# Two-layer streaming encoder on eight cores: first third of the frames ahead, attention by frames with the division behind the value product, and projection blocks between the attention units

### What is the reference?

```python
for i in range(DEPTH):            # layer 0: convolution module, layer 1: attention
    h = modulate(rmsnorm(x, g_norm[i, 0]), sh1, sc1)
    m = conformer_conv(h) if i == 0 else swa_attention(h)   # each ends in a projection (w_out, w_o)
    x = x + ga1 * rmsnorm(m, g_norm[i, 1])
    h = modulate(rmsnorm(x, g_norm[i, 2]), sh2, sc2)
    g, v = split(h @ w_up)
    f = (gelu(causal_dwconv3(g)) * v) @ w_down
    x = x + ga2 * rmsnorm(f, g_norm[i, 3])

# swa_attention: 32 heads of 64, 4 key/value heads, chunks of 64 queries with 192 keys
s = einsum('bnqhgd,bnkhd->bnhgqk', qb, kb) * ATTN_SCALE + bias   # masked where not valid
mx = max(max(s), sink)
p = exp(s - mx)
p = p / (sum(p) + exp(sink - mx))
o = einsum('bnhgqk,bnkhd->bnqhgd', p, vb)
return o @ w_o
```

### What does the change do?

At each edge all blocks of tile 0 are now computed first, and those of tiles 1 and 2 come behind them while tile 0's steps run; the weights of these blocks are loaded a second time (16 of `w_out`, 15 pieces of the first `w_down`, 16 of `w_o`). Six pairs of modulation blocks, where there were three, stand behind the down blocks of all three tiles. The units of attention run by chunk of frames instead of by pair of heads. The 13 query blocks of tile 2 (weights loaded again) and then the 16 `w_o` blocks of tile 0 are computed in parts between the units, each over two units. The probabilities are no longer divided: they are transposed as they are, the value product gives queries by features for two units in one bank, VectorE divides that by the sums, and TensorE turns it back. VectorE takes the copies of the transposes of every second unit. Scores have two PSUM banks instead of four. `edge_plan` orders the steps of the edges anew, so that tile 2's "r" steps can stand between tile 1's.

```diff
 NSTEP = 76
+A_OF = (16, 48, 76)
+FILLB = 6
+AHEAD = 11
...
-        if i < 13:
+        if i < AHEAD - 1:
             return self.mods_down(layer, i)
-        return self.mods_down(layer, 13) + self.mods_down(layer, 14) + self.mods_down(layer, 15) if i == 13 else []
+        return [x for k in range(AHEAD - 1, NCH) for x in self.mods_down(layer, k)] if i == AHEAD - 1 else []
...
-        for i in range(NCH):
-            L.append((("out", i), self.w_out[i], 2048))
+        for again in range(2):
+            for i in range(NCH):
+                L.append((("out", again, i), self.w_out[i], 2048))
...
-                for i in range(NCH):
-                    L.append((("o", i), self.w_o[i], 2048))
+                for i in range(3, NCH):
+                    L.append((("q2", i), self.w_q[i], 2048))
+                for again in range(2):
+                    for i in range(NCH):
+                        L.append((("o", again, i), self.w_o[i], 2048))
...
+            def down(i, again):
+                for p, (c0, c1) in enumerate(PIECES):
+                    L.append((("down", layer, again, i, p), self.w_down[layer, i, :, c0 * 128:c1 * 128], (c1 - c0) * 128))
             for i in range(NCH):
-                for p, (c0, c1) in enumerate(PIECES):
-                    L.append((("down", layer, i, p), self.w_down[layer, i, :, c0 * 128:c1 * 128], (c1 - c0) * 128))
+                down(i, 0)
                 mod(self.after_down(layer, i))
+            if layer == 0:
+                for i in range(AHEAD, NCH):
+                    down(i, 1)
...
-        for e, base, rows, nl, first in (("e1", 30, 16, 7, "up"), ("e2", 30, 44, 2, "kvq"), ("e3", BASE1, 16, 7, "up")):
+        for e, base, rows, first in (("e1", 30, 16, "up"), ("e2", 30, 44, "kvq"), ("e3", BASE1, 16, "up")):
             tl = tiles_from(base)
-            last = range(NCH - nl, NCH)
-            slots = [("L", i, t) for t in (1, 2) for i in last]
-            cost = [(pe_us(rows, tl[t][1] - tl[t][0]), 0.0) for t in (1, 2) for i in last]
-            opens = [0, nl, 2 * nl]
+            if e == "e1":
+                order = [(i, t) for t in (1, 2) for i in range(7)] + [(i, t) for i in (7, 8) for t in (1, 2)]
+                order += [(i, t) for t in (1, 2) for i in range(9, NCH)]
+                opens = [7, len(order) - 7, len(order)]
+            elif e == "e2":
+                order = [(i, t) for i in range(AHEAD, 14) for t in (1, 2)] + [(i, t) for t in (1, 2) for i in (14, 15)]
+                opens = [0, len(order) - 2, len(order)]
+            else:
+                order = [(i, t) for i in range(9) for t in (1, 2)] + [(i, t) for t in (1, 2) for i in range(9, NCH)]
+                opens = [0, len(order) - 7, len(order)]
+            slots = [("L", i, t) for i, t in order]
+            cost = [(pe_us(rows + 1, tl[t][1] - tl[t][0]), 0.0) for i, t in order]
...
-        half, f = divmod(u, 2)
-        p, job = divmod(half, 19)
-        kvh = 2 * p + f
+        job, kvh = divmod(u, 4)
+        p, f = divmod(kvh, 2)
...
+    def filler(self, n):
+
+
+        if n < NCH - 3:
+            return "Q", 3 + n, 2
+        return ("O", n - (NCH - 3), 0) if n < 2 * NCH - 3 else None
 
     def up_order(self):
...
+        ln_stats(0, range(NCH), 0)
+        ln_stats(1, range(NCH), 1)
+        h.wait_ge(*S["zz"](("z", NCH - 1, 0)))
+        for i in range(NCH):
             proj("out", "out", i, 0, 30, self.Z)
+            ln_stats(2, [i], MODB)
...
-        for i in range(14):
+        for i in range(AHEAD):
             for t in range(3):
                 down(0, i, t, 30)
             if i == 0:
                 h.wait_ge(*S["modv"](("evac", 1, 0, 48)))
             mod(self.after_down(0, i))
-        for i in (14, 15):
+        for i in range(AHEAD, NCH):
             down(0, i, 0, 30)
...
-            for t in range(3):
+            for t in range(2):
                 queries(i, t)
...
-                h.wait_ge(*ev(("q", NCH - 1, 2)))
+                h.wait_ge(*ev(("q", NCH - 1, 1)))
                 h.wait_ge(*S["bt"]("mask"))
                 h.wait_ge(*S["d_ak"]("vsc"))
+            if u == A_OF[1]:
+                h.wait_ge(*ev(("q", NCH - 1, 2)))
...
-                    bi = take(("s", u, b // 2), (S["sb"], (u, "add", b // 2)), (u % 2) * 2 + b // 2)
+                    bi = take(("s", u, b // 2), (S["sb"], (u, "add", b // 2)), b // 2)
...
+            bi = take(("t", u), self.turned(u), 2 + u % 2)
             T = PS[bi][:, :].bitcast(BF16)
             k0, k1, _ = g["vb"]
-            h.wait_ge(*S["nrm"](u))
...
+        def weighted(q):
+            bank = PS[take(("pv", q), (S["ob"], q), 4)]
+            for u in (2 * q, 2 * q + 1):
+                g = self.unit(u)
+                rows, v, (k0, k1, m) = g["rows"], slice(64 * g["kvh"], 64 * g["kvh"] + 64), g["vb"]
+                va = self.VT[:, g["va"][2], v] if g["va"] else self.VSC[:, g["s"], v]
+                sig, at = self.turned(u)
+                h.wait_ge(*sig(at))
+                for b in range(g["nb"]):
+                    out, cols = bank[0:rows, 256 * g["f"] + 64 * b:256 * g["f"] + 64 * b + 64], slice(b * rows, (b + 1) * rows)
+                    h.matmul(out, lhsT=self.PTA[u % 4][:, cols], rhs=va, start=True, stop=False)
+                    x = h.matmul(out, lhsT=self.PTB[u % 4][k0:k1, cols], rhs=self.VT[k0:k1, m, v], start=False, stop=True)
+            x.then_inc(*mm.up(("pv", q)))
+
+        def back(q):
+            g = self.unit(2 * q)
+            rows = g["rows"]
+            bank = PS[take(("back", q), (S["ov"], q), 7)][:, :].bitcast(BF16)
+            h.wait_ge(*S["ob"](q))
+            for b in range(g["nb"]):
+                x = h.transpose(bank[:, b * rows:(b + 1) * rows], self.OB[q % 2][0:rows, b, :], self.IDB[0:rows, 0:rows])
+            x.then_inc(*mm.up(("back", q)))
+
+        def fill(k):
+            n, half = divmod(k, 2)
+            blk = self.filler(n)
+            if not blk:
+                return
+            kind, i, t = blk
+            a, b = tiles_from(BASE1)[t]
+            key = ("q" if kind == "Q" else "o", i, t)
+            if kind == "O" and i == 0 and half == 0:
+                h.wait_ge(*S["ov"](A_OF[0] // 2 - 1))
+            wk, wt = weight(("q2", i) if kind == "Q" else ("o", 0, i))
+            if half == 0:
+                take(key, (ev if kind == "Q" else S["sq"], key), FILLB)
+            for c in range(6) if half == 0 else range(6, NCH):
+                x = h.matmul(PS[FILLB][:, 0:b - a], lhsT=wt[:, c, :], rhs=rows_in(self.H, t, BASE1, c), start=(c == 0),
+                             stop=(c == NCH - 1))
+            if half:
+                x.then_inc(*mm.up(key))
+                self.notes["last", wk] = key
+                if kind == "O":
+                    late.append(("o", i, t, b - a))
+
+        scores(0)
+        for k in range(NSTEP + 9):
             if 0 <= k - 2 < NSTEP:
                 turn(k - 2)
-            if k >= 3:
-                weighted(k - 3)
+            if k % 2 == 0 and 0 <= k - 6 < NSTEP:
+                weighted((k - 6) // 2)
+            if k % 2 == 0 and 0 <= k - 8 < NSTEP:
+                back((k - 8) // 2)
+            if k + 1 < NSTEP:
+                scores(k + 1)
+            if k % 2 == 0:
+                late_stat()
+            fill(k)
-        h.wait_ge(*S["ov"](NSTEP - 1))
-        for i in range(9):
-            for t in range(3):
-                proj("o", "o", i, t, BASE1, self.H)
-        for i in range(9, NCH):
-            proj("o", "o", i, 0, BASE1, self.H)
+        h.wait_ge(*S["ov"](NSTEP // 2 - 1))
...
+        for k in range(NSTEP + 3):
+            blk = self.filler(k // 2 - 1) if k % 2 == 0 and k else None
+            if blk and blk[0] == "Q":
+                kvq(blk)
+            elif blk:
+                evac_proj("o", blk[1], blk[2], BASE1, self.Z, 0.0)
+            if 0 <= k - 1 < NSTEP:
+                softmax(k - 1)
+            if k % 2 and 0 <= k - 3 < NSTEP:
+                turned(k - 3)
+        n = edge("e3", "o", 2, 3, lambda s: evac_proj("o", s[1], s[2], BASE1, self.Z, 0.0), 1)
...
+        def turned(u):
+            g = self.unit(u)
+            n, (k0, k1, _) = g["rows"] * g["nb"], g["vb"]
+            T = PS[2 + u % 2][:, :].bitcast(BF16)
+            h.wait_ge(*mm(("t", u)))
+            if u >= 4:
+                h.wait_ge(*mm(("pv", u // 2 - 2)))
+            h.tensor_copy(out=self.PTA[u % 4][:, 0:n], in_=T[:, 0:n])
+            h.tensor_copy(out=self.PTB[u % 4][k0:k1, 0:n], in_=T[k0:k1, 512:512 + n]).then_inc(*S["td"].up(u))
...
+        def inverse(q):
+            g = self.unit(2 * q)
+            r, nb = g["rows"], g["nb"]
+            h.wait_ge(*S["ex"](2 * q + 1))
+            if q >= 4:
+                h.wait_ge(*S["ob"](q - 4))
+            h.reciprocal(out=self.RD[q % 4][0:r, :, 0:nb], in_=self.DEN[q % 4][0:r, :, 0:nb]).then_inc(*S["nrm"].up(q))
+
+        def divided(q):
+            g = self.unit(2 * q)
```

(109 more changed lines are left out.)

172 lines of the change are left out of this document (65 added, 107 removed).

### What does the profiler show before the change?

How to read it: one execution, slowest core, us unless ns; L and a number is a source line. 1 busy time by engine, 2 the same in 40 slices (tenths; PEclk the granted TensorE clock), 3 DMA queues, 4 the chain that set the end, 5 groups by cost and what they waited for, 6 DMA issues and landing times.

```text
span 3942.0 us, 63284 instructions; the slowest of 8 cores (3917.9 to 3942.0 us)
## 1 busy us (share of the span) xinstructions
PE 3438.1 (87%) x23640; PEld 1911.7 (48%) x23640; DVE 1340.7 (34%) x2690; ACT 1178.6 (30%) x3316; POOL 293.4 (7%) x569
## 2 busy tenths in 40 slices
PE   5599977966999999999996797779669999999994
PEld 3345532523555555555553453336336656665652
DVE  1211124254444444400005318770554444440005
ACT  4311136544222222211104426663542222221111
POOL 1101110000010101011110000000000000000000
PEclk8699988987999999999997895559879999999997
DMA  8978880665656575666667530003644444444347
GB/s 205 176 157 160 160 157 1 124 143 106 109 95 110 92 113 95 108 99 99 99 111 188 130 64 1 1 1 55 161 90 86 82 85 87 82 84 71 65 73 191
DMA packets 155595, 405.52 MB, mean 103 GB/s; under 512 B 18496, under 2 KB 57760, under 8 KB 155040
## 3 DMA queue, kind: packets, MB, share of 16 engines
q0 software_dynamic: 79584, 283.41, 43.8%
q1 hardware_dynamic: 75712, 118.06, 10.9%
HBM read 620.52 MB, written 42.21 MB: 168 GB/s over the span
## 4 chain that ended last, share of the span: by engine, by line
PE 76%; DMA 7%; ACT 6%; DVE 5%; issue 4%; SPq 1%; DVEq 0%; ACTq 0%; POOL 0%; POOLq 0%
PE ps L496 70%; DMA Z<-rs 3%; DMA WT<-w_mod 2%; PE ps L621 2%; ACT H L859 2%; DVE X L1179 2%; ACT X L1101 1%; DMA Z<-xin 1%; PE ps L777 1%; PE ps L776 1%; DVE X L1414 1%; DVE X L1417 1%; PE ps L762 1%; PE ps L644 1%; PE ps L789 1%
## 5 line engine op out<-in xcount | busy, mean ns | idle before, releaser
L496 PE MATMUL ps<-H,WT 128*128 128x512 bf16 (+4 forms) x11520 | 1984.4, 334 | 155.2 <-ACT H L859 143.8
L496 PEld LDWEIGHTS ps<-H,WT 128*128 128x128 bf16 x11520 | 1104.1, 99 | 1001.1 <-issue 190.1
L496 PE MATMUL ps<-X,WT 128*128 128x384 bf16 (+3 forms) x2688 | 465.7, 331 | 0.0
L496 PE MATMUL ps<-Z,WT 128*128 128x384 bf16 (+3 forms) x2304 | 430.7, 341 | 22.6 <-ACT Z L1023 16.3
L496 PEld LDWEIGHTS ps<-X,WT 128*128 128x128 bf16 x2688 | 256.9, 98 | 193.6 <-issue 1.0
L496 PEld LDWEIGHTS ps<-Z,WT 128*128 128x128 bf16 x2304 | 223.6, 99 | 202.2 <-issue 37.8
L868 ACT ACTIVATE H<-ps 128x384 bf16<-128x384 f32 (+3 forms) x96 | 47.9, 499 | 633.1 <-PE ps L496 633.1
L1179 DVE SCALAR_TENSOR_TENSOR X<-H,DER,ST 128x32 f32<-128x32 bf16 (+4 forms) x160 | 68.0, 469 | 377.3 <-ACT ST L851 377.3
L1466 POOL DMA_DIRECT2D WT<-w_up x176 | 93.2, 530 | 1373.6 <-PE ps L496 1373.6
L914 ACT ACTIVATE X<-X 128x386 f32<-128x386 f32 (+3 forms) x156 | 83.3, 534 | 349.0 <-DVE X L1241 348.9
L859 ACT ACTIVATE H<-Z,MODT,DER 128x32 bf16<-128x32 f32 (+5 forms) x320 | 158.3, 581 | 52.2 <-DVE Z L1173 52.2
(11 more groups left out here) (136 smaller groups left out, 2874.0 us busy)
## 6 DMA issues: line engine op xcount, KB each, us to landing
WT<-w_mod POOLq DMA_DIRECT2D x192, 512.0 KB, 10.2
WT<-w_up POOLq DMA_DIRECT2D x176, 512.0 KB, 7.1
WT<-w_down POOLq DMA_DIRECT2D x64, 512.0 KB, 10.0
X<-X SPq DMA_DIRECT2D x256, 85.6 KB, 6.8
WT<-w_in POOLq DMA_DIRECT2D x30, 512.0 KB, 9.3
rs<-X SPq DMA_DIRECT2D x3, 4096.0 KB, 13.9
WT<-w_down POOLq DMA_DIRECT2D x32, 384.0 KB, 7.4
Z<-rs SPq DMA_DIRECT2D x48, 256.0 KB, 5.6
```

Source lines behind the costliest of these rows:

```text
L496: x = h.matmul(out, lhsT=l, rhs=r, start=(first and i == 0), stop=(last and i == n - 1))
```

### How long did it take before?

| what | value |
|---|---|
| median of 3 runs | 3932.18 us |
| profiled execution, its own time | 3943.57 us |
| its span, slowest core (5) | 3942.0 us |
| spans of the 8 cores | 3917.9 to 3942.0 us, granted clock 0.898 to 0.901 |
| PE busy | 3438.1 us (87%) |
| DVE, ACT, POOL busy | 1340.7, 1178.6, 293.4 us |
| chain that ended last | PE 76%, DMA 7%, ACT 6%, DVE 5%, issue 4% |
| DMA | 405.52 MB, mean 103 GB/s |

### What did the forecast say?

TensorE was taken to bound the long stretches, but VectorE to be fullest in attention and TensorE idle at the edges. 3932 - 65 (attention) - 80 (edges) + 15 (weights) = 3802; predicted 3800 us, 8 in 10 between 3735 and 3865.

### Did it help?

New time over old: 0.9953, so close to no change.

The changed kernel takes 3911.49 us, the median on its chip, against 3932.18 us: the ratio is 0.9953 with a 95% interval of 0.9939 to 0.9966, or 13 to 24 us less. The forecast was 3800 us. The spans of its 8 cores are 3877.9 to 3909.6 us, the granted clock 0.905 to 0.907.

A forecast was written before the change was run, and what follows sets the result against it.

The forecast's parts named there:

- attention with its blocks: Attention: 27 us from less VectorE work plus 56 us of blocks put into TensorE's gaps, 83 us, taken as 65.
- the three edges: Edges: blocks of tiles 1 and 2 cover tile 0's steps, regaining 30, 25 and 25 us of 211.
- e1: First edge, at w_out's blocks: TensorE idle 73 us, of which 30 were to be regained.
- e3: Third edge, at w_o's blocks behind attention: TensorE idle 73 us, of which 25 were to be regained.
- the 56 us of query and w_o blocks: Attention: tile 2's query blocks (34 us) and tile 0's w_o blocks (about 22 us) go into TensorE's gaps.
- 18 us of caution: Attention: 83 us taken as 65, as part of the blocks would run at the lower clock and delay scores.
- the condition: Attention: the 83 us gain holds if denser work brings TensorE's clock up.
- likeliest case: Whole kernel: denser work raises attention's clock, blocks fill gaps, edges regain 80 us; 3800 us.
- bad case: Attention's clock stays at 0.50, blocks cost double (112 us), repeated weights eat edges' gain: 3950 us; slower by over 0.2%: 0.05.
- The term that held: Attention without its blocks: VectorE, still fullest, falls from 247 to about 220 us, so 285 us for 312.
- e2: Second edge, at w_down's blocks: TensorE idle 65 us, of which 25 were to be regained.
- The weights: Edges: weights loaded twice and modulation blocks in a row ahead of w_down make TensorE wait for DMA, about 15 us.

### Why was the prediction wrong?

The change was forecast to save 132 us, 3932 to 3800, and saved 21. Of the two large gains, attention with its blocks was put at 65 us and gave about 16, and the three edges were put at 80 us and gave about 18. The main cause is the same for both: work was moved to places where TensorE had no idle time that this work could fill. In attention TensorE is busy for all of 150 us once the blocks are out. At e1 and e3 it stands idle for as long as before (76 us for 72, 72 for 73), as its long waits there are for the inputs of tiles 1 and 2 and the work was put behind tile 0's blocks.

**In attention TensorE, at its lower clock, is the limit, so there were no gaps for the blocks.** The forecast took VectorE for the fullest engine after the change (220 of 285 us) and gave the 56 us of query and w_o blocks away for free, less 18 us of caution. With the blocks left out of attention and e3 in its old order, attention runs 289.9 us from the first to the last scores, and in 150 us from its middle TensorE is busy for all 150.00, at a granted clock of 0.50 (1.2 GHz), VectorE for 99. Put between the units, the blocks lengthen it to 354.1 us: 64.2 us inside for 57.7 us outside. The kernel with all blocks outside is not slower than the full change (ratio to the kernel before 0.9901, interval 0.9868 to 0.9935, against 0.9953).

**What the forecast read wrongly.** In the profile before, TensorE was busy 246 of 312 us in attention at a clock of 0.50. The forecast added up what VectorE would lose and left TensorE's own sum undone. The value product, 4 matmuls of 512 columns for two units, had become 16 of 64 columns, each with a stationary operand of its own, and 4 transposes came behind it. In the changed kernel such products start 0.17 us apart (2483.34 and 2483.51 us): loading the operand takes 101 to 106 ns, and 64 columns at 1.2 GHz are 53 ns. The wide ones started 0.56 us apart (2440.32 and 2440.88 us). By an estimate from these spacings a pair of units went from 4 x 0.56 = 2.2 us to 16 x 0.17 = 2.7 us, and the 4 transposes add 0.54 us: some 1 us more per pair. In the attention without blocks one pair follows another every 8.44 us, so its 289.9 us are some 34 full pairs, which makes 246 + 34 = 280 us of work for TensorE alone in the 285 us that the forecast wanted for all of attention. The Trainium skill, "TensorE: Matmul & The Clock Gate", section "LDWEIGHTS (loading the stationary operand)", says that the load's time goes with the operand's columns and not with its rows. The trace agrees as to rows: 128 columns take 106 ns with 128 rows and 101 ns with 64. It doesn't as to columns: the loads of 64 columns for the transposes take 128 ns in the same stretch.

**The clock was the condition, and only half of it came.** The forecast's likeliest case wanted denser work to bring the clock up. With query blocks of 384 columns between the units it is 0.81, with w_o blocks of 194 columns it falls back to 0.50, though TensorE is busy 160 of 160 us. With the w_o blocks widened by 192 useless columns the clock is 0.80 and attention is 7 us shorter (347.2 for 354.1). The mechanism that the forecast named for its bad case, blocks paid at double price, is thus what happened in the w_o part. The Trainium skill, same page, section "Part 4: PE-mode transpose", says that transposes don't bring the full clock; the traces agree as far as attention, with transposes, short products and no blocks, stays at 0.50 while fully busy.

**The term that held.** Attention alone was forecast to fall by 27 us, and fell by 25.3 (315.2 to 289.9 us). That the number held is luck, as the reason given for it was wrong: TensorE sets the new length, not VectorE. VectorE has 193.5 us of work in it, less than the 220 forecast: a copy of the transposes takes 415 ns there and not ScalarE's 585, and the copy to H 414 ns and not 687.

**The edges gave about 18 us, not 80.** This is the larger miss. The forecast read some 70 us of TensorE's idle time at each of three edges and took 25 to 30 us of each as recoverable, by putting all of tile 0's blocks first. The idle time at e1 is 76 us after for 72 before, and at e3 72 for 73; only at e2 it fell, from 65 to 47 us. What was left as it was is the work behind tile 1's last block, 7 blocks of tile 2 and the first up blocks of tile 0, and the work behind tile 2's. At e3 TensorE waits 13.1 us for tile 1's next input (20.4 before) and then 25.2 us for tile 2's (30.2 before); at e1 23.6 us and 22.1 us (21.8 and 30.2 before). With all 16 blocks of tile 2 behind tile 1 at e3 the wait for tile 1's input went away and the ratio fell from 0.9953 to 0.9917, 14 us less, in spite of a third load of the weights. So that part of the miss is shown. TensorE still stood idle for 65 of 270 us in that kernel, 22.1 us of it for tile 2's input, with transfers of old rows of up to 20.4 us on the chain of work. What this rest would need wasn't tried. The 17 us gained up to the end of e1 are not the edge's by this trace: TensorE's idle time of 25.5 us from 600 to 690 us, in the layer norm before it, went down by 18 us, for one tile's sums were moved between the projection blocks, and from 690 us to the end of e1 its idle time rose by 7.5 us.

**The weights were sized too small.** The forecast took 15 us in all for the weights that TensorE would wait for. Ahead of e2 alone its idle time rose from 0.5 to 33 us between 1920 and 2040 us, at a DMA share of 0.95, and the profile puts 24.9 us of it down to weights: 12 modulation weights in a row, each used for about 0.6 us, and then w_down's weights for a single tile. With the same modulation blocks spread evenly among the down blocks the kernel has a ratio of 0.9890 (lowest time 3891.70 us), 25 us less than the full change. With three fewer tile-0 blocks ahead at e2 (14 and 15 alone) and 6 modulation blocks in a row instead of 12 those waits shrink to 6.6 us, but first scores start at the same time, 2303.9 us for 2303.2: at e2 the gain of the edge and the loss by weights cancel.

So in place of 132 us forecast, the sum in the two traces is: up to the end of e1 -17, up to the end of e2 +9, attention with its two neighbours 38.9 - 33.4 - 24.3 = -19, the rest -6, together -32 us between the profiled spans, and 21 us between the medians. An estimate by the forecast's terms: attention 19 less some 3 us that belong to e3, so 16; the edges nothing at e1, 25 - 9 = 15 to 16 us at e2 without the waits for weights, some 3 at e3, so about 18; weights 25 against. The other 17.6 us, in the layer norm, and 5.9 us, behind e3, the forecast didn't have. Without them these terms come to about 9 us, so the right direction rests in good part on gains that were not foreseen.

### What carries over to other kernels?

Before work is put into an engine's gaps, add up that engine's own time after the change, at the clock that the stretch shows: TensorE here went from 246 of 312 us to 150 of 150 us busy at 1.2 GHz, as the new value product gave it more to do and the rest of attention got shorter. To cover a chain of steps, find the tile whose input the engine waits for and put work behind that tile's last block; more cover for tile 0 gave nothing at e1 and little at e3. When weights are streamed through a ring, keep those with little use each apart from one another.

### What did the runs show of the hardware?

A fully busy TensorE can stay at the lower clock: 150.00 of 150 us busy at 0.50 with transposes and products of 64 and 192 columns. Adding columns whose results are dropped raised it to 0.80 over 160 us and cost no time (3905.76 us for 3911.49, intervals overlapping). Value products of 64 columns, each with an operand of its own, started 0.17 us apart at the clock of 0.50; 64 columns at 1.2 GHz are 53 ns of that, by estimate. VectorE copied 512 bf16 columns from PSUM in 414 to 417 ns, where ScalarE took 585 to 598. What lets the clock rise in a mix of narrow and wide matmuls was tried at two widths only.
